# A hybrid encoder trunk on eight cores: the last tile's last MLP chunks, norm, residual and stores in two halves of 256 tokens

### What does this kernel compute?

```python
h2 = rmsnorm(x, g_ff_pre) * (1.0 + scale_f[:, None]) + shift_f[:, None]
y2 = jnp.square(jax.nn.relu(h2 @ w_ff1)) @ w_ff2
return x + gate_f[:, None] * rmsnorm(y2, g_ff_post)
```

### What was edited?

The common walk ends at u = 194 (`U_LAST`) on TensorE, ScalarE and VectorE in the last layer. What was u = 195 to 197 becomes six parts, `LAST_PARTS`: chunks 5, 6, 7 for the first 256 tokens of tile 3, then the same three for the last 256. Each part is 32 matmuls of 128x256, a copy and a square of 128x256; each half has its own pair of matmuls with ones, its own root, its own eight residual steps and its own four stores of 256 KB. The last matmul of tile 2's sum of squares stands behind the 24th matmul of the first part, the pair of half 0 behind the 24th matmul of the fourth. Tile 2's root stands ahead of the first part on ScalarE. On VectorE tile 2's residual follows at once, with the sums of half 0 behind its steps 0 and 2; the sums of half 1 stand behind steps 2 and 5 of half 0's residual. New line numbers: `last_tile` L829, `half_stats` L841 and L843, `last_part` L1176 and L1186, `last_root` L1194 and L1197, `sum_half` L1600, `residual_half` L1610 and L1613; older lines move down (L776 to L782, L946 to L975, L890 to L919, L919 and L922 to L948 and L951, L1244 and L1247 to L1306 and L1309).

```diff
+U_LAST = 195
+LAST_PARTS = [(half, c) for half in range(2) for c in range(5, 8)]
...
     if (l, hf) == (DEPTH - 1, 1):
-        return [(c, tl) for c in range(5) for tl in range(2)] + [(c, tl) for tl in range(2) for c in range(5, 8)]
+        return [(c, tl) for c in range(5) for tl in range(2)] + [(c, 0) for c in range(5, 8)]
     return [(c, tl) for c in range(KD) for tl in range(2)]
...
-            last = {**RES_AT, ("ff", 2): (196, 8)}, SQX_AT, STAT_AT, {**RSTD_AT, ("f4", 2): 196}, MULT_AT, MODU_AT
             return tuple({key: at for key, at in table.items()
-                          if key[0] != "p1" and key not in (("ff", 3), ("f4", 3))} for table in last)
+                          if key[0] != "p1" and key not in (("ff", 2), ("ff", 3), ("f4", 2), ("f4", 3))}
+                         for table in every)
...
+            def last_tile():
+                l = DEPTH - 1
+                for half, c in LAST_PARTS:
+                    s = ring_slot(("f3", l, 1, c))
+                    out, full = next_bank(("y3", half, c), 6)
+                    for kc in range(32):
+                        mm = e.matmul(out[:, 0:TT // 2], lhsT=k32(s)[:, kc, :], rhs=aT(kc, 1)[:, half_cols(half)],
+                                      start=kc == 0, stop=kc == 31)
+                        if (half, c, kc) == (0, 5, 23):
+                            y_stats(l, "f4", 2, KD - 1)
+                        if (half, c, kc) == (1, 5, 23):
+                            half_stats(0)
+                    mm.then_inc(full, 1)
+                half_stats(1)
+
+            def half_stats(half):
+                out, full = open_bank(("st3", half), 7 - half)
+                e.wait_ge(sum_ready.sem, sum_ready["half", half, KD - 2])
+                e.matmul(out[:, 0:TT // 2], lhsT=ones_bf[:], rhs=sum_bf[:, 1, half_cols(half)], start=True, stop=False)
+                e.wait_ge(sqf_ready.sem, sqf_ready["half", half, KD - 1])
+                e.matmul(out[:, 0:TT // 2], lhsT=ones_bf[:], rhs=last_sq[:, 1, half_cols(half)], start=False,
+                         stop=True).then_inc(full, 1)
+
             e.wait_ge(const_ready.sem, const_ready["ones"])
             x_stats(0, "p1", 0)
             for n in range(4):
...
-                stretch(l, range(0, U_QKV[0] if last else U_END))
-            y_stats(DEPTH - 1, "f4", 3, 7)
+                stretch(l, range(0, U_LAST if last else U_END))
+            last_tile()
 
...
+                key = ("y3", half, c)
+                y = y_of("f4", 3, c)[:, cols]
+                e.wait_ge(*banks.filled(key))
+                e.activation(out=y, in_=ps[banks.at(key)][:, 0:TT // 2], func=AF.Copy).then_inc(banks.release(key), 1)
+                if c == KD - 1:
+                    dst = last_sq[:, 1, cols]
+                else:
+                    if c == 5 and half == 0:
+                        e.wait_ge(sum_ready.sem, sum_ready[l, 2, KD - 2])
+                    elif half == 1:
+                        e.wait_ge(sum_ready.sem, sum_ready["half", 0, KD - 2])
+                    dst = sqf[c % 2][:, cols]
+                e.wait_ge(*banks.released(key))
+                e.activation(out=dst, in_=y, func=AF.Square).then_inc(
+                    sqf_ready.sem, sqf_ready.mark(("half", half, c)))
+
+            def last_root(half):
+                key = ("st3", half)
+                dst = ry[:, 1, half_cols(half)]
+                e.wait_ge(*banks.filled(key))
+                e.wait_ge(x_ready.sem, x_ready[DEPTH - 1, "ff", 1, KD - 1])
+                e.activation(out=dst, in_=ps[banks.at(key)][:, 0:TT // 2], func=AF.Ln, bias=eps_t[:],
+                             scale=1.0 / D).then_inc(banks.release(key), 1)
+                e.wait_ge(*banks.released(key))
+                e.activation(out=dst, in_=dst, func=AF.Exp, scale=-0.5).then_inc(
+                    rstd_ready.sem, rstd_ready.mark(("half", half)))
+
             silu_c(0)
...
-            reciprocal_root(DEPTH - 1, "f4", 3)
+                stretch(l, range(0, U_LAST if last else U_END))
+            reciprocal_root(DEPTH - 1, "f4", 2)
+            for half, c in LAST_PARTS:
+                last_part(half, c)
+                if c == KD - 1:
+                    last_root(half)
...
+                l, cols = DEPTH - 1, half_cols(half)
+                acc = xr[:, 1, cols]
+                e.wait_ge(sqf_ready.sem, sqf_ready["half", half, c])
+                e.wait_ge(sum_ready.sem, sum_ready[l, 3, 4] if c == 5 else sum_ready["half", half, 5])
+                e.tensor_tensor(out=sum_bf[:, 1, cols] if c == KD - 2 else acc, in0=acc, in1=sqf[c % 2][:, cols],
+                                op=ALU.add).then_inc(sum_ready.sem, sum_ready.mark(("half", half, c)))
+
+            def residual_half(half, k):
+                l, cols = DEPTH - 1, half_cols(half)
+                yk, xk = y_of("ff", 3, k)[:, cols], x_of(l, "ff", 3)[:, k, cols]
+                if k == 0:
+                    e.wait_ge(rstd_ready.sem, rstd_ready["half", half])
+                    if half == 0:
+                        e.wait_ge(x_in[3].sem, x_in[3][l, "ff"])
+                e.tensor_tensor(out=yk, in0=yk, in1=ry[:, 1, cols], op=ALU.mult).then_inc(
+                    yr_ready.sem, yr_ready.mark(("half", half, k)))
+                e.wait_ge(yr_ready.sem, yr_ready["half", half, k])
+                e.scalar_tensor_tensor(out=xk, in0=yk, scalar=der[:, l, 24 + k:25 + k], in1=xk,
+                                       op0=ALU.mult, op1=ALU.add).then_inc(
+                    x_ready.sem, x_ready.mark(("half", half, k)))
+
             e.memset(ones_bf[:], 1.0).then_inc(const_ready.sem, const_ready.mark("ones"))
...
-                residual(DEPTH - 1, "ff", 3, k)
+                residual(DEPTH - 1, "ff", 2, k)
+                if k in (0, 2):
+                    sum_half(0, 5 + k // 2)
+            for k in range(KD):
+                residual_half(0, k)
+                if k in (2, 5):
+                    sum_half(1, 5 + k // 3)
+            for k in range(KD):
+                residual_half(1, k)
...
+                                e.wait_ge(x_ready.sem, x_ready["half", half, k + 1])
+                                store(t, ov[:, k:k + 2, t0:t0 + TT // 2], xsl[:, 1, k:k + 2, half_cols(half)], (l, "ff"))
+                        continue
+                    if last and t == 2:
                         for k in range(0, KD, 2):
                             e.wait_ge(x_ready.sem, x_ready[l, "ff", t, k + 1])
                             store(t, ov[:, k:k + 2, tsl(t)], xsl[:, t % 2, k:k + 2, :], (l, "ff"))
```

More of the change, by code:

```diff
@@ L502, in square_slot, with half_cols @@
             return added.index((k, t % 2)) % 2
+        def half_cols(half):
+            return slice(half * TT // 2, (half + 1) * TT // 2)
         def first_x(e, t):
@@ L1140, in stretch, with last_part @@
                         modulate(layer_of(what, l), what, t, k)
+            def last_part(half, c):
+                l, cols = DEPTH - 1, half_cols(half)
[24 more added lines that the diff above has]
+                    rstd_ready.sem, rstd_ready.mark(("half", half)))
             silu_c(0)
@@ L1531, in stretch, with sum_half @@
                         multiply(layer_of(what, l), what, t, k)
+            def sum_half(half, c):
+                l, cols = DEPTH - 1, half_cols(half)
[5 more added lines that the diff above has]
+            def residual_half(half, k):
+                l, cols = DEPTH - 1, half_cols(half)
+                yk, xk = y_of("ff", 3, k)[:, cols], x_of(l, "ff", 3)[:, k, cols]
[9 more added lines that the diff above has]
+                    x_ready.sem, x_ready.mark(("half", half, k)))
             e.memset(ones_bf[:], 1.0).then_inc(const_ready.sem, const_ready.mark("ones"))
@@ L1773, in sync_program @@
                 for t in range(NT):
-                    if last and t >= 2:
+                    if last and t == 3:
+                        for half in range(2):
+                            t0 = t * TT + half * TT // 2
+                            for k in range(0, KD, 2):
+                                e.wait_ge(x_ready.sem, x_ready["half", half, k + 1])
+                                store(t, ov[:, k:k + 2, t0:t0 + TT // 2], xsl[:, 1, k:k + 2, half_cols(half)], (l, "ff"))
+                        continue
+                    if last and t == 2:
                         for k in range(0, KD, 2):
```

### What did one profiled run look like?

The page is one execution under the profiler, slowest core; times in us unless marked ns, Lnnn a source line. Parts: engine busy times, 40 slices in busy tenths (PEclk is TensorE's granted clock), DMA queues, the critical chain, the costliest instruction groups (busy, mean ns, idle before and its releaser), DMA issues.

```text
span 2111.7 us, 31481 instructions; the slowest of 8 cores (2108.3 to 2111.8 us)
## 1 busy us (share of the span) xinstructions
PE 2023.8 (96%) x9856; PEld 930.8 (44%) x9856; DVE 1152.3 (55%) x1655; ACT 1042.9 (49%) x1791; POOL 248.9 (12%) x472
## 2 busy tenths in 40 slices
PE   2989999999999999999998999999999999999995
PEld 1444444444444444444444444444444444444442
DVE  1467866787578400851156786666747851154214
ACT  2789994222586311652147999722237652133211
POOL 5032241000000000000022223200000000000000
PEclk9999999999999999999999999999999999999998
DMA  9403005666366444574431301444534655558452
GB/s 176 128 2 61 14 9 88 101 102 100 100 140 151 72 77 80 114 188 78 80 81 41 61 2 21 66 78 73 94 101 108 120 112 80 80 109 195 76 80 80
DMA packets 27662, 185.84 MB, mean 88 GB/s; under 512 B 3952, under 2 KB 4080, under 8 KB 8944
## 3 DMA queue, kind: packets, MB, share of 16 engines
q0 software_dynamic: 19216, 130.13, 37.5%
q1 hardware_dynamic: 8288, 53.69, 7.5%
HBM read 282.47 MB, written 25.17 MB: 146 GB/s over the span
## 4 chain that ended last, share of the span: by engine, by line
PE 88%; DVE 4%; DMA 2%; issue 2%; ACT 2%; POOL 1%; DVEq 0%; ACTq 0%; another core or an unknown queue 0%; POOLq 0%
PE ps L765 21%; PE ps L776 21%; PE ps L724 15%; PE ps L685 5%; PE ps L739 5%; PE ps L700 5%; PE ps L638 5%; PE ps L754 4%; PE ps L628 3%; DMA X<-xT 2%; PE ps L604 2%; DVE xr L1338 1%; PE ps L549 1%; DVE X L1247 1%; PE ps L583 1%
## 5 line engine op out<-in xcount | busy, mean ns | idle before, releaser
L765 PE MATMUL ps<-H,ring 128*128 128x512 bf16 x2048 | 446.6, 379 | 0.0
L776 PE MATMUL ps<-M,ring 128*128 128x512 bf16 x2048 | 444.0, 379 | 0.0
L991 ACT ACTIVATE X<-ps,bias_sb 128x512 bf16<-128x512 f32 (+3 forms) x640 | 360.9, 631 | 27.2 <-PE ps L685 22.7
L724 PE MATMUL ps<-H,ring 128*128 128x512 bf16 x1536 | 362.8, 379 | 0.0
L765 PEld LDWEIGHTS ps<-H,ring 128*128 128x128 bf16 x2048 | 200.4, 98 | 241.6
L776 PEld LDWEIGHTS ps<-M,ring 128*128 128x128 bf16 x2048 | 200.4, 98 | 241.6
L1078 ACT ACTIVATE Y<-ps 128x512 f32<-128x512 f32 x192 | 114.0, 597 | 297.3 <-PE ps L724 297.2
L946 ACT ACTIVATE Y<-ps 128x512 f32<-128x512 f32 x100 | 59.4, 594 | 361.0 <-PE ps L776 361.0
L724 PEld LDWEIGHTS ps<-H,ring 128*128 128x128 bf16 x1536 | 150.1, 98 | 180.7
L700 PE MATMUL ps<-X,M 128*128 128x512 bf16 (+3 forms) x640 | 220.9, 347 | 4.2 <-POOL X L1682 4.1
L1580 POOL DMA_DIRECT2D ring<-w_tiles x94 | 50.2, 535 | 1151.0 <-PE ps L765 440.2
(11 more groups left out here) (149 smaller groups left out, 2194.2 us busy)
## 6 DMA issues: line engine op xcount, KB each, us to landing
ring<-w_tiles POOLq DMA_DIRECT2D x94, 1024.0 KB, 9.9
X<-w_ada POOLq DMA_DIRECT2D x20, 1024.0 KB, 10.0
xmix<-M SPq DMA_DIRECT2D x4, 2048.0 KB, 10.2
xff<-X SPq DMA_DIRECT2D x4, 2048.0 KB, 7.5
X<-xmix SPq DMA_DIRECT2D x4, 2048.0 KB, 13.8
Y<-xT POOLq DMA_DIRECT2D x4, 1024.0 KB, 31.0
X<-xT SPq DMA_DIRECT2D x2, 2048.0 KB, 12.8
M<-xT SPq DMA_DIRECT2D x2, 2048.0 KB, 9.7
```

What stands on the lines that cost most here:

```text
L724: mm = e.matmul(out[:], lhsT=k8(s)[:, k, b * 128:(b + 1) * 128], rhs=H[:, t, k, :], start=k == 0, stop=k == KD - 1)
L765: mm = e.matmul(out[:], lhsT=k8(s)[:, k, cc * 128:(cc + 1) * 128], rhs=H[:, hf * 2 + tl, k, :], start=k == 0, stop=k == KD - 1)
L776: mm = e.matmul(out[:], lhsT=k32(s)[:, kc, :], rhs=aT(kc, tl), start=kc == 0, stop=kc == 31)
L991: e.activation(out=PT[:, n % 8, off:TT], in_=ps[n % 3][:, off:TT], func=AF.Exp, bias=bias_sb[:, g, h, j:j + 1], scale=0.125).then_inc(bank ...
```

### How fast was the old version?

| | us |
|---|---|
| median of 3 runs (lowest, highest) | 2113.19 (2112.69, 2113.33) |
| the profiled execution | 2113.34 |
| its span, slowest core (core 0) | 2111.8 |
| spans of all cores | 2108.3 to 2111.8 |
| mean granted TensorE clock, all cores | 0.994 to 0.995 |

### Did it help?

The kernel needs nearly the same time, 0.42% less.

| | before | the change |
|---|---|---|
| median, us | 2113.19 | 2104.8 |
| lowest, highest | 2112.69, 2113.41 | 2103.53, 2107.04 |
| ratio | | 0.9958, 95% interval 0.9948 to 0.9969 |
| span of the profiled execution, slowest core | 2111.8 | 2105.5 |
| spans of all cores | 2108.3 to 2111.8 | 2099.8 to 2105.5 |

The change is faster by 8.4 us between the medians, and by 0.42% in the ratio. The forecast was 2105.0. Times and ratios leave out executions in which one die ran at a lower clock than the other.

What follows compares the result with a forecast made beforehand. VectorE's queue was taken to bound the tail: its end at 2100.8 plus 2.72 us of store gives a 2103.5 us span, 8.3 below 2111.8, so 2113.34 - 8.3 = 2105.0 us; range 2103.3 to 2107.8.

Steps and rivals of the forecast that it cites:

- What bounds the tail: End of the kernel: VectorE's queue, 16 chunk steps of 1.464 us without a gap, 23.42 us, bounds the tail.
- Part 1: Tile 2's root and residual: with half-wide matmuls 0.108 us apart, VectorE starts at 2072.58, 12.4 us earlier.
- Part 2: VectorE's residual work: half steps of 0.930 us and four additions of 0.38 make 28.1 us in place of 23.4.
- Part 3: Roots of tile 3's halves: half 0's covered by 2.3 us, half 1's without cover, a gap of 0.1 us.
- Part 4: Stores at the end: half the bytes in the last store, 2.72 us behind VectorE's end in place of 3.42.
- The sum: Whole span: VectorE's end at 2100.8 plus 2.72 gives 2103.5, 8.3 us less than 2111.8.
- The late second root: Rival, end of tile 3: the second root comes late or half steps are dearer, 2106 to 2109 us; chance 0.12.
- Slower by weight loads: Rival, TensorE's 256-wide matmuls: weight loads not hidden, 0.20 us a matmul, 2121.1 us; chance 0.04.
- the halves do nothing: Rival, tile 3's residual: only tile 2's earlier root counts, 2109.3 to 2114.7 us; chance 0.05.

Runs made afterwards that it cites:

- the late root: The changed kernel with tile 2's root on ScalarE moved behind tile 3's third half part instead of ahead of the first; 2113.95 us, ratio to before 1.0002.
- interleaved: The changed kernel with VectorE issuing the next chunk's product ahead of each chunk's second operation; 2101.1 to 2103.3 us, ratio to before 0.9946.
- the later addition: The changed kernel with half 1's second addition of squares moved from behind step 5 to behind step 7 of half 0's residual; 2106.6 to 2107.8 us.
- the single stores: The changed kernel with tile 3 stored one chunk at a time, 16 stores of 128 KB in place of 8 of 256 KB; 2104.4 to 2104.6 us.
- the doubled matmuls: The changed kernel with the 32 matmuls of the very last half part done twice; 2106.14 and 2107.64 us.

### Why was the prediction right, and where it was off?

**What bounds the tail: right.** VectorE's queue did. A later start (the late root) went to the end whole, 8.6 us of 8.6; shorter steps (interleaved) shortened it until another bound came.

**Part 1: right.** 4.76 us from tile 3's first matmul to VectorE, measured 4.80; 0.108 us a matmul, measured 0.109.

**Part 2: right in sum, with two errors that cancel.** The half step of 0.930 us was 0.925 to 0.93, from a straight line between rows of 128 and 512 columns. The additions cost 0.33 each (2076.22 to the next product at 2076.55) and not 0.38, which is 0.2 us less in all. Against that, once in half 1, VectorE's second operation came 0.88 us behind its product in place of 0.52 (2097.01 and 2097.89): 0.36 us that I had not in the sum. It stands at this same step on all eight cores, and in the four runs that leave half 1's residual as it is (the late root, the later addition, the single stores, the doubled matmuls), whatever else moves there; the interleaved version has no such gap. That points to this place in VectorE's program rather than to chance or to what the other engines do at the time. The row names only its own product as what it waited for, so the cause stays open. From start to end VectorE took 28.24 us, for 28.1 + 0.1. 16 half steps took 3.1 us more than 8 wide ones would, so the trace agrees with the rule of the Trainium skill's page "VectorE: DVE Perf Modes" that small pieces pay the fixed latency again; but the halves let VectorE work on tile 3 while its last chunks are still in TensorE, and in all were worth 4.6 us.

**Part 3: right on half 1's root, wrong in TensorE's slack.** No cover was left: the root and VectorE's queue were ready together, with no gap to see, and taking two steps of cover away opened 1.97 us. The 1.65 us from the last sum matmul to the product were 1.51. I had put 1.5 us between the last square and the sum matmul that waits for the addition; the trace shows 2092.50 and 2093.65, and the doubled matmuls hid 0.9. The term mis-sized is the square's readiness, 2090.1, which I took from the start of the sum matmul before less 0.43, with 0.108 for each matmul; so the distance at which TensorE decides is 0.114 us by estimate and not 0.116. The clock did not fall ahead of these two matmuls: TensorE idled 2.02 us there and had 1.00. The 0.2 us that the prediction named for a fallen clock did come in the run with the later addition, behind 3.88 us of idling.

**Part 4: 0.2 us too much.** 2.51 us behind VectorE where I had 2.72, and 3.42 before. The forecast's 0.70 for a burst of 256 KB less covers most of the 0.91; what the rest is, no run shows. Before, the cores were not alike, 3.1 us on core 3 and 4.3 on core 7 behind VectorE's end, so a single core's 3.42 was not a firm base, and it was luck that it lay near the mean of 3.48.

**The sum.** From tile 3's first matmul to the end of the span 35.7 us were forecast and 35.55 measured. The step that said 4.0 us for the earlier root and 4.3 for the halves measured 3.9 and 4.6. That the median came within 0.2 us of the forecast is closer than such a sum or six executions 3.5 us apart can be trusted for; the tail is the better test, and it agrees within 0.15.

**The rivals.** The late second root was within 0.1 us of deciding, but did not. Slower by weight loads: refuted by 0.109 at 256 columns and 0.083 at 192. That the halves do nothing: they do 4.6 us, though only with the early root.

What I did not foresee is the spread of the mark, up to 5.7 us among cores, which makes the profiled execution 2107.04 and the slowest core another one. It lies ahead of the change, and its cause was not looked for.

### What carries over to other kernels?

At the end of a kernel, read which queue runs without a gap and ask when its first piece of work could have started; here two entries of a table hid 8 us of idle time; moving them by one unit let VectorE start 7.1 us earlier (10.24 us behind the mark for 17.36) and was worth 3.9. Splitting the last tile pays only once that engine starts early, since each narrower instruction costs more than its share (0.42 us for half of a 0.69), and its worth ends where the second part's own chain (last matmul, square, sum, root) begins to bound. Then look inside the steps: a wait of an engine for its own last result can be filled with the next piece's first operation, which here was worth another 2.7 us with no change of work.
